# Weight and token sums of the split gate products: from VectorE between the levels to GpSimd in its own order

## What was changed

The four token sums, and the three instructions of weight sums for each of the nine split units, are issued by GpSimd, one unit after another. GpSimd starts them when the semaphore `recurrence_in` is at 2. From the third unit on it also waits until both tiles of the unit two before are full, since that unit's products read the same buffer. The calls in VectorE's program, and the table of their places, go.

```diff
-GATE_SUMS = {"m0": 0, (0, 1): 1, (0, 3): 2, (0, 5): 3, (0, "s0"): 4, (1, 0): 5, (1, 1): 6, (1, 3): 7, (1, 5): 8}
...
-def gate_tokens_dve(p, dve, first):
+def gate_tokens_pool(p, pool):
     a11, a12, a21, a22 = quarters(p.hT)
     s1, s2, s3, s4 = p.gate_tokens
...
+    pool.e.wait_ge(p.sem("recurrence_in"), 2)
+    pool.e.tensor_tensor(s1, a21, a22, ALU.add).then_inc(pool.event("gate_sums"), 1)
+    pool.e.wait_ge(p.sem("gate_sums"), 1)
+    pool.e.tensor_tensor(s2, s1, a11, ALU.subtract).then_inc(pool.event("gate_sums"), 1)
+    pool.e.tensor_tensor(s3, a11, a21, ALU.subtract).then_inc(pool.event("gate_sums"), 1)
+    pool.e.wait_ge(p.sem("gate_sums"), 2)
+    pool.e.tensor_tensor(s4, a12, s2, ALU.subtract).then_inc(pool.event("gate_sums"), 1)
...
-def gate_sums_dve(p, dve, j):
+def gate_sums_pool(p, pool, j):
     v = p.mark["gate_unit"] + j
-    dve.e.wait_ge(p.slot_loaded[v % RING_SLOTS], 16 * DEPTH * LAYER_UNITS // SLOTS + 16 * (v // RING_SLOTS + 1))
+    pool.e.wait_ge(p.slot_loaded[v % RING_SLOTS], 16 * DEPTH * LAYER_UNITS // SLOTS + 16 * (v // RING_SLOTS + 1))
+    if j >= 2:
+        pool.e.wait_ge(p.gate_tiles.full, GATE_PLAIN + 2 * (j - 1))
     u, sums = p.ring_slots[v % RING_SLOTS], p.gate_sums[j % 2]
...
+    pool.e.tensor_tensor(sums[:, 0:1024], u[:, 512:1536], u[:, 0:1024], ALU.subtract).then_inc(pool.event("gate_sums"), 1)
+    pool.e.wait_ge(p.sem("gate_sums"), GATE_TOKENS + 3 * j + 1)
+    pool.e.tensor_tensor(sums[:, 1024:1536], u[:, 1024:1536], sums[:, 0:512], ALU.subtract).then_inc(pool.event("gate_sums"), 1)
+    pool.e.wait_ge(p.sem("gate_sums"), GATE_TOKENS + 3 * j + 2)
+    pool.e.tensor_tensor(sums[:, 1536:2048], u[:, 1536:2048], sums[:, 1024:1536], ALU.subtract).then_inc(pool.event("gate_sums"), 1)
...
@@ gate_work_dve
-    if at in GATE_SUMS:
-        gate_sums_dve(p, dve, GATE_SUMS[at])
...
@@ second_dve, in the loops over e and m
-            if m == 0:
-                gate_tokens_dve(p, dve, e)
...
-            gate_sums_dve(p, dve, GATE_SUMS["m0"])
...
@@ second_pool
     pool.e.memset(flat(p.zp[1]), 0.0).then_inc(pool.event("pads_zeroed"), 1)
+    gate_tokens_pool(p, pool)
+    for j in range(GATE_SPLIT):
+        gate_sums_pool(p, pool, j)
```

More of the change, by code:

```diff
@@ L2506, in gate_sums_dve @@
+def gate_sums_pool(p, pool, j):
     v = p.mark["gate_unit"] + j
-    dve.e.wait_ge(p.slot_loaded[v % RING_SLOTS], 16 * DEPTH * LAYER_UNITS // SLOTS + 16 * (v // RING_SLOTS + 1))
+    pool.e.wait_ge(p.slot_loaded[v % RING_SLOTS], 16 * DEPTH * LAYER_UNITS // SLOTS + 16 * (v // RING_SLOTS + 1))
+    if j >= 2:
+        pool.e.wait_ge(p.gate_tiles.full, GATE_PLAIN + 2 * (j - 1))
     u, sums = p.ring_slots[v % RING_SLOTS], p.gate_sums[j % 2]
-    dve.e.tensor_tensor(sums[:, 0:1024], u[:, 512:1536], u[:, 0:1024], ALU.subtract).then_inc(dve.event("gate_sums"), 1)
```

## The program it belongs to

```python
proj = jnp.einsum('bsd,dn->bsn', hn, w_in[l])            # hn: 256 tokens x 1024
p_rwkv, p_pool, p_att, p_gate = jnp.split(proj, split_at, axis=-1)
...
gates = jax.nn.sigmoid(p_gate).reshape(B, S, N_BRANCH, D)   # 3 x 1024 columns
merged = (gates[:, :, 0] * (y_a @ w_branch_rwkv[l]) + gates[:, :, 1] * (y_b @ w_branch_pool[l])
          + gates[:, :, 2] * (y_c @ w_branch_attn[l]))
x = x + merged @ w_out[l]
x = x + expert_choice_ffn(rms_norm(x, norm_ffn[l]), router[l], exp_gate[l], exp_up[l], exp_down[l])
```

## The kernel as it stood

| | before |
|---|---|
| median of 3 runs | 1742.18 us |
| profiled execution, own time | 1740.04 us |
| its span | 1738.2 us |
| TensorE (PE) busy | 1564.5 us, 90% |
| VectorE (DVE) busy | 841.7 us, 48% |
| ScalarE (ACT) busy | 377.2 us, 22% |
| GpSimd (POOL) busy | 2.2 us, 6 instructions |
| chain that ended last, by engine | PE 74%, DMA 19%, DVE 3% |

### Profiler output for the unedited kernel

The page is one execution under the profiler, slowest core; times in us unless marked ns, Lnnn a source line. Parts: engine busy times, 40 slices in busy tenths (PEclk is TensorE's granted clock), DMA queues, the critical chain, the costliest instruction groups (busy, mean ns, idle before and its releaser), DMA issues.

```text
span 1738.2 us, 26463 instructions
## 1 busy us (share of the span) xinstructions
PE 1564.5 (90%) x10938; PEld 1090.1 (63%) x10938; DVE 841.7 (48%) x1699; ACT 377.2 (22%) x952; POOL 2.2 (0%) x6
## 2 busy tenths in 40 slices
PE   9999999999999999999999999999999756656655
PEld 5877888884488787888648778999854212112111
DVE  6676567665577765765646578564522000000001
ACT  4362131110225422311002571111211000000001
POOL 0000000000000000000000000000000000000000
PEclk9999999999999999999999999999999888677788
DMA  9324335444542242543543322121898999999998
GB/s 394 130 74 157 134 122 211 156 183 169 203 173 97 80 188 73 190 190 146 194 176 146 114 104 77 73 76 51 335 390 358 427 425 424 424 425 425 422 423 332
DMA packets 50050, 386.37 MB, mean 222 GB/s; under 512 B 5648, under 2 KB 6160, under 8 KB 10384
## 3 DMA queue, kind: packets, MB, share of 16 engines
q1 hardware_dynamic: 47952, 375.16, 54.3%
q10 hardware_dynamic: 1984, 9.57, 1.4%
HBM read 383.65 MB, written 1.05 MB: 221 GB/s over the span
## 4 chain that ended last, share of the span: by engine, by line
PE 74%; DMA 19%; DVE 3%; ACT 2%; SPq 2%; issue 1%; DVEq 0%; ACTq 0%
PE ps L239 53%; DMA arena<-in_stream 7%; DMA par<-in_stream 7%; DMA ring<-in_stream 4%; PE ps L2399 3%; PE ps L1127 2%; PE ps L1625 2%; DMA const<-in_stream 1%; PE ps L243 1%; PE ps L1226 1%; PE ps L776 1%; PE ps L1286 1%; PE ps L1259 1%; SPq L3833 1%; SPq L3801 1%
## 5 line engine op out<-in xcount | busy, mean ns | idle before, releaser
L239 PE MATMUL ps<-arena 128*128 128x256 f32 (+4 forms) x2364 | 524.4, 478 | 77.8 <-DMA arena<-in_stream 66.9
L239 PEld LDWEIGHTS ps<-arena 128*128 128x128 f32 (+1 forms) x2364 | 307.5, 171 | 255.9 <-issue 115.4
L239 PE MATMUL ps<-ring,arena 128*128 128x256 f32 (+5 forms) x1172 | 326.0, 517 | 40.6 <-DMA ring<-in_stream 35.4
L239 PEld LDWEIGHTS ps<-ring,arena 128*128 128x128 f32 (+1 forms) x1172 | 179.3, 177 | 161.4 <-issue 80.5
L239 PE MATMUL ps<-arena,ring 128*128 128x256 f32 (+1 forms) x1140 | 235.5, 354 | 0.0
L239 PEld LDWEIGHTS ps<-arena,ring 128*128 128x128 f32 x1140 | 191.2, 191 | 29.0 <-issue 9.6
L3080 DVE TENSOR_TENSOR arena<-arena,ps 128x512 f32<-128x512 f32 x8 | 5.5, 688 | 300.4 <-PE ps L2858 300.4
L2858 PE MATMUL ps<-arena 128*32 128x512 f32 x218 | 132.8, 735 | 0.0
L1174 ACT ACTIVATE arena<-arena,small 128x256 f32<-128x256 f32 x112 | 55.7, 498 | 58.4 <-DVE small L1161 42.0
L239 PE MATMUL ps<-arena,spare 128*128 128x128 f32 x510 | 65.5, 278 | 0.0
L239 PEld LDWEIGHTS ps<-arena,spare 128*128 128x128 f32 x510 | 60.4, 192 | 0.7
(11 more groups left out here) (476 smaller groups left out, 2024.7 us busy)
## 6 DMA issues: line engine op xcount, KB each, us to landing
ring<-in_stream SPq DMA_DIRECT2D x131, 1024.0 KB, 5.0
arena<-in_stream SPq DMA_DIRECT2D x111, 1024.0 KB, 15.4
arena<-in_stream SPq DMA_DIRECT2D x24, 2048.0 KB, 36.4
ring<-in_stream SPq DMA_DIRECT2D x12, 2048.0 KB, 31.8
spare<-in_stream SPq DMA_DIRECT2D x5, 2048.0 KB, 39.2
par<-in_stream SPq DMA_DIRECT2D x8, 1024.0 KB, 38.2
const<-in_stream SPq DMA_DIRECT2D x8, 1024.0 KB, 38.5
spare<-in_stream SPq DMA_DIRECT2D x6, 1024.0 KB, 8.2
```

The source lines that it names most:

```text
L239: ins = self.pe.e.matmul(out, lhsT, rhs, start=start, stop=stop)
```

## Timing with the edit

Run time went up by 0.53%.

The kernel became slower. The median is 1751.11 us, against 1742.62 us before (6 runs of each); the ratio is 1.0053, 95% interval 1.0041 to 1.0064, that is 7 to 11 us. One of the six runs after took 5491.7 us; the ratio leaves it out, and the median moves by 0.2 us without it. The forecast was 1742.5 us, range 1740.0 to 1747.5, with 0.27 for slower.

The account below looks back on a forecast made before the run. The prediction took TensorE to set the time in the second block's recurrence, busy 147.89 of 149.00 us. Its sum: 1742.2 us, less 0 to 1 gained, plus 0 to 2 of delay, giving 1742.5 us, range 1740.0 to 1747.5.

Parts of the forecast that it names:

- 0.27 for slower: Whole kernel: chance 0.27 of ending slower by over 0.2%, beside 0.68 for within 0.2% and 0.05 for faster.
- The gain is 0 to 1 us: Second block's recurrence: taking about 26 us of sums off VectorE gives back at most TensorE's 1.1 us of idle time.
- TensorE should find the sums ready: Recurrence units, every 16 us or so: GpSimd's sums, allowed a whole unit ahead, are ready even at twice the estimated price.
- the 4 us estimated: GpSimd's time for one unit of weight sums, from twice its memset time per element; 1.9 us for the wide sum.
- The token sums may delay the first products by up to 1 us: Start of the recurrence: token sums now run beside VectorE's pooling windows and may delay TensorE's first products, up to 1 us.
- The strongest way to slower: about 1750 us: State updates: GpSimd and VectorE hinder each other reading two SBUF operands, 0.9 us for each of nine units, about 1750 us.
- about 4 us of room before its product: Recurrence levels: a level mask on VectorE can come about 4 us later before TensorE's product needs it.

## Afterwards

### Why the prediction was wrong

**The main cause.** The change made the kernel slower (medians 1742.62 and 1751.11 us, ratio 1.0053) because GpSimd's sums run beside VectorE's pooling windows, ten instructions in a row that VectorE runs just before it empties TensorE's first PSUM tiles of the recurrence. Both engines then have instructions with two operands in SBUF, and one waits until the other's instruction is over. The windows took 16.9 us in place of 7.2, VectorE emptied TensorE's tiles that much later, and TensorE waited for it 5.8 us, then ran some 4 us at the lower clock (0.50 granted), which cost 2.1 us more. With GpSimd's start put behind the windows and nothing else changed, the kernel took 1743.72 us, 0.11% above the kernel before (0.01 to 0.21%), and the wait was gone. With all sums left on VectorE and ten two-operand GpSimd instructions of the same sizes added beside the windows, it took 1747.88 us, 0.34% above (0.21 to 0.46%), with the same stretched windows and the same wait. With memsets in their place, 19 us of them, it took 1741.13 us against 1741.47 (ratio 0.9991 to 1.0012).

**"The gain is 0 to 1 us", as TensorE sets the time: borne out as far as the runs go.** TensorE was busy 147.9 of 149.0 us of the recurrence, so almost nothing of the 26 us taken from VectorE could be given back. No version with the sums on GpSimd was faster than before.

**"TensorE should find the sums ready": right.** It never waited for one. A unit of sums took about 5.1 us in place of the 4 us estimated (2.36 us for 1024 elements and 1.27 us for 512), with some 16 us from unit to unit. The Trainium skill, "GPSIMD Engine Reference", section "3.1 Elementwise — side-by-side cycle accounting", puts a two-operand float32 instruction of 2048 elements at 1.96 times VectorE's time; the traces come close to it, with 2.36 us against 1.22 at 1024 elements, 1.93 times.

**"The token sums may delay the first products by up to 1 us": this term failed.** The delay was 5.8 us, and 7.9 with the clock. Three things were left out of it.
- It counted four token sums. But the weight sums of the first two units are held by nothing either, so GpSimd ran ten instructions in a row, from 1048.7 to 1068.0 us. With the token sums alone beside the windows, these stretched by 3.8 us and no wait of TensorE for them was listed.
- It did not work out what one meeting costs. The windows are nine two-operand instructions and a copy, in a row; eight of the nine were held by a GpSimd instruction each, at 0.9 to 2.0 us apiece, and together took 9.7 us longer. The room behind them was 4.1 us, and it could be read from the trace before: the tiles that TensorE needed were empty at about 1056.6 us, and it took them up at 1060.7.
- It left out the clock. The granted clock was 0.50 from 1066.8 to about 1071 us, behind the idle stretch, and had been 1.00 all through the stage before.

**"The strongest way to slower: about 1750 us", by two engines that hinder each other: the mechanism right, the place wrong.** It had the two engines hold each other up at the state updates, once for each unit, 0.9 us at a time. All four state updates kept their 0.69 us. Of the seven bursts of sums behind the windows only one cost TensorE anything, 0.8 us, and it met a level mask: the prediction gave every level mask about 4 us of room before its product, but at the first level of the second half there was about 1.1 us, and the mask came about 2 us late. The number of 1750 us came out right by chance: one stretch of ten GpSimd instructions did nearly all. The range ended at 1747.5 us and so left out the case that the prediction itself called the strongest. The Trainium skill, "SBUF — State Buffer", section "SBUF: two separate sides", says that one of the two engines takes the shared ports for a whole instruction, and that a VectorE instruction with two SBUF inputs is concerned only by GpSimd instructions that read SBUF. The runs agree on both: a VectorE instruction of 0.43 us took 2.46 us when it met a GpSimd one of 1024 elements, and beside ten memsets it kept its 0.43 us. By that rule the windows should have been the first place to look.

So the step that failed is the size of the clash at the windows, put at 0 to 1 us where it was 7.9; and the chance of slower, 0.27, was too low for a clash that was already named.

### What to carry to other kernels

Before work goes to GpSimd, list what VectorE runs at that time: each of its instructions with two SBUF operands may have to wait out a whole two-operand GpSimd instruction (0.9 to 2.0 us more each here), while the four with an operand in PSUM took 2.47 us beside GpSimd's sums and 2.48 without. Look hardest at the start of the GpSimd program, where nothing paces it, and compare the added time with the room before the next engine needs VectorE's result. Where TensorE set the time, work taken from VectorE gained nothing, and a wait of 5.8 us cost 2.1 us of slow clock on top.

### What the runs showed of the hardware

- GpSimd is held as well: its first token sum took 2.84 us, beside a VectorE instruction of 1.28 us and a COPY of 0.69, where 1.27 us is usual. With GpSimd's start put behind the windows, the same first sum took 1.28 us, so it was no cost of starting. The engines alternate, and neither goes first for good.
- Beside GpSimd memsets one VectorE instruction took longer, the single-source COPY from SBUF to SBUF (1.29 us in place of 0.69, seen once), and no two-operand one.
- The granted clock was once at its lower level after a much shorter pause. In the profiled execution of the kernel with GpSimd behind the windows, TensorE paused 0.78 us at about 1159.8 us, and the granted clock was then at 0.50 until about 1172 us; the recurrence took 171.44 us, 5.0 more than before. The changed kernel and the one with token sums alone beside the windows had a pause of the same length at the same place and kept a clock of 1.00, so what decides it is not shown. How often it happens was not measured; it may be part of the spread of that kernel's times (1739.6 to 1748.5 us). Busy times of that execution by stretch, with the granted clock third from the right:

```profile
1160.00:1164.00 4.00, 3.45 (x84) 3.45 (x86) 1.31 (x4) 0.63 (x2) 0.00 (x0) 0.73 0.01 4
...
1168.00:1172.00 4.00, 4.00 (x24) 3.94 (x22) 1.02 (x2) 0.00 (x0) 0.00 (x0) 0.50 0.00 0
1172.00:1176.00 4.00, 4.00 (x103) 3.88 (x103) 1.13 (x3) 0.93 (x3) 3.25 (x2) 0.99 0.54 172
```
